# Eight-core hybrid attention encoder: values moved ahead of all projections of a step

## The chip, the cores and the metric

The kernel runs on all 8 cores of one Trainium2 chip. Each core computes 10240 consecutive tokens of the batch with the same program and no exchange between cores. The metric is device time in microseconds of the slowest core.

## What is computed

One layer of an encoder with D = 1024 over ten sequences of 8192 tokens. For each sequence, with weights shared by all:

```
h    = rms_norm(x, g_pre) * (1 + scale) + shift          # shift, scale, gate from the conditioning vector
qa, ka, va, za, qb, kb, vb, zb, ga, gb = split(h @ w_in)
oa   = neighbourhood_attention(qa, ka, va, rpb) * silu(za)      # 8 heads, grid 64 wide, window 8 x 16
ob   = sliding_window_attention(qb, kb, vb, sink) * silu(zb)    # 8 heads, 2 key heads, |t - s| <= 128
y    = (sigmoid(ga) * (oa @ w_pa) + sigmoid(gb) * (ob @ w_pb)) @ w_out
out  = x + gate * rms_norm(y, g_post)
```

## The kernel before

**Blocks and steps.** A core owns 10240 tokens, 20 blocks of 512 (`n_tb` = 20, block number k from 0). `work_order(n_tb)` writes one flat list of items, `order`, and every engine's program (`pe_prog`, `act_prog`, `dve_prog`, `pool_prog`, `sp_prog`) walks that same list and issues its own part of each item, in order. So the list alone sets the order of each queue; semaphores do the rest.

A block has 28 steps: `na_steps` gives 16 of neighbourhood attention (two halves of the heads, eight each), `sw_steps` 12 of sliding window attention (four query tiles, three key tiles each). A step issues the item ("qk", step), the scores: matmuls with 64 rows of keys as weights (L565 neighbourhood, L572 sliding window) into the one score tile S. ScalarE takes Exp of S into one of three PT buffers (L806); the next scores wait for it. DVE multiplies PT by a table (L867, L863, L855, L858 neighbourhood; L843, L837, L840 sliding window). The values, item ("pv", step), follow LAG = 2 steps later: eight matmuls of 65 columns with PT as weights and VA or VB moving (L600 and L611), summed in one of two tiles OB0 and OB1.

**Units in OB.** Each unit of OB is summed over several steps and then finished by an item ("fin", ...) on DVE: reciprocal of the sum of weights (L896 or L909, for sliding window after an addition of the sink, L904) and the division (L886) into oabN or oabS. A sliding window fin finishes two units, the last of a half of the neighbourhood part has two fins. `unit_free` in `values` makes TensorE wait, before the first matmul of a unit, until the unit that used this tile before, two back, is divided (semaphore `s_oab`). A fin stands in the list right behind the values that complete it (`fin_after`), a "turn" (transpose of the divided tile on TensorE, L545, then multiplication by the gate on DVE, L1049 and L1052) one step later.

**Projections.** Everything else on TensorE is a fill: T (transposes of the normalized input, L535, emptied by ScalarE, L759), KA, QA, QB, KB (emptied by ScalarE), VB and VA (emptied by DVE, L993 and L1000), Z (Tanh on ScalarE, L784, then DVE, L1008), G (Tanh on ScalarE), P (L680, emptied by DVE, L1017; its second half is followed by an addition on GpSimd, L1117), Y (L690; square on ScalarE, L794, multiplication on DVE, L1027). Fills rotate through four banks MM0 to MM3; a fill waits until the one four before it is emptied (`bank_of`). All of a block's fills stand in one list `fills`, each with a weight (P 0.5, T 0.3, all others 1), and in step si the planner places them up to `goal`, the share (si + 1)/28 of the total. Before, it does so in two portions: up to halfway to the goal behind the scores (called A in what follows), and the rest behind the values, the fins and the turns (called B). A fill goes only if `ready` allows: P not while a turn of its own block waits, Z not while one of an earlier block waits, T from step 12, KA and QA from step 15, VA from step 18.

**Y and res.** Y of block k-1 come last among the fills of block k, two in a step, in steps 24 to 27. Behind the second Y of a tile, the last loop of `work_order` inserts ("res", ...), the final scaling and the addition of x on DVE (L1036): two items later, or ahead of the next Y if that comes first. GpSimd then stores the tile, and behind the second res of a block loads xr for its fourth tile; res of that tile waits for this load.

**Queues.** SP loads the weights of each unit of projections as soon as the unit four back is used up (`load_unit`), ScalarE's queue the input tiles, GpSimd's xr and y.

Of the kernel before, what the change touches and what calls it, by code (L numbers as in the profile page):

```python
# [42 lines left out]
def na_steps(k):  # L43
    return [(k, 0, hh, y) for hh in range(2) for y in range(8)]


def sw_steps(k):
    return [(k, 1, t, y) for t in range(4) for y in range(3)]


def weight(item):
    return {"P": 0.5, "T": 0.3}.get(item[0], 1.0)


def z_items(k, zi):
    return [("Z", k, zi, t) for t in range(4)]


def h_items(k):
    out = []  # L60
    for fc in range(8):
        out += [("G", k, fc, 0), ("G", k, fc, 1), ("P", k, fc, 0), ("P", k, fc, 1)]
    return out


def out_items(k):
    return [("Y", k, t, half) for t in range(4) for half in range(2)]


def norm_items(j):  # L70
    out = [("X", j, 0), ("X", j, 1)]
    for t in range(4):
        out += [("NS", j, t), ("NC", j, t)]
        if t + 2 < 4:
            out.append(("X", j, t + 2))
    return out


def four(what, k):
    return [(what, k, i) for i in range(4)]  # L80


def work_order(n_tb):
    order = []
    order += norm_items(0) + [("tables", 12), ("tables", 13), ("tables", 14)] + norm_items(1)
    order += four("T", 0) + four("KA", 0) + four("T", 1) + four("KA", 1)
    order += [("X", 2, 0), ("X", 2, 1)]
    work = four("VA", 0) + four("VA", 1) + [("KB", 0), ("VB", 0), ("KB", 1), ("VB", 1)] + four("QA", 0)
    for i, item in enumerate(work):
        order.append(item)  # L90
        if 1 <= i <= 12:
            order.append(("tables", i - 1))
    lagging = []
    turns = []

    def fin_after(s):
        k, kind, x, y = s
        if kind == 0:
            if y % 2 == 1:
                order.append(("fin", k, 0, x, y // 2))  # L100
            if y == 7:
                order.append(("fin", k, 0, x, 4))
            if x == 1 and y in (3, 5, 7):
                turns.append([2, ("turn", k, 0, y // 2)])
            if x == 1 and y == 7:
                turns.append([2, ("turn", k, 0, 0)])
        elif y == 2:
            order.append(("fin", k, 1, x, 0))
            turns.append([2, ("turn", k, 1, x)])

    def value_step():
        s = lagging.pop(0)
        order.append(("pv",) + s)
        fin_after(s)

    for k in range(n_tb):
        st = na_steps(k) + sw_steps(k)
        fills = [("KB", k + 1), ("VB", k + 1)] if k > 0 else []
        fills += four("QB", k) + z_items(k, 0)
        hs = h_items(k - 1) if k > 0 else []  # L120
        more = k + 2 <= n_tb
        tr = four("T", k + 2) if more else []
        zs = z_items(k, 1)
        fills += hs + tr[0:2]
        for i in range(3):
            fills += zs[i:i + 1] + tr[i + 2:i + 3]
        fills += zs[3:4]
        if k + 1 < n_tb:
            fills += four("QA", k + 1)
        if more:  # L130
            fills += four("KA", k + 2) + four("VA", k + 2)
        fills += out_items(k - 1) if k > 0 else [("gate", 0, 0), ("gate", 0, 1)]
        norms = {}
        if more:
            for t in range(4):
                norms.setdefault(1 + 3 * t, []).append(("NS", k + 2, t))
                norms.setdefault(2 + 3 * t, []).append(("NC", k + 2, t))
                nxt = (k + 2, t + 2) if t < 2 else (k + 3, t - 2)
                if nxt[0] <= n_tb:
                    norms.setdefault(3 + 3 * t, []).append(("X",) + nxt)  # L140
        total = sum(weight(f) for f in fills)
        done = 0.0
        n_na = 16

        def ready(f, si):
            if f[0] == "P" and any(w[1][1] == f[1] for w in turns):
                return False
            if f[0] == "Z" and any(w[1][1] < f[1] for w in turns):
                return False
            if f[0] == "T" and si < 12:  # L150
                return False
            return not (f[0] in ("KA", "QA") and si < n_na - 1 or f[0] == "VA" and si < n_na + LAG)

        def turns_go():
            while turns and turns[0][0] <= 0 and not any(f[0] == "Z" and f[1:3] == turns[0][1][1:3] for f in fills):
                order.append(turns.pop(0)[1])

        for si, s in enumerate(st):
            order.append(("qk",) + s)
            lagging.append(s)  # L160
            order += norms.get(si, [])
            goal = total * (si + 1) / len(st)
            half = (done + goal) / 2
            while fills and done + weight(fills[0]) / 2 < half and ready(fills[0], si):
                done += weight(fills[0])
                order.append(fills.pop(0))
            if len(lagging) > LAG:
                value_step()
            for w in turns:
                w[0] -= 1  # L170
            turns_go()
            while fills and done + weight(fills[0]) / 2 < goal and ready(fills[0], si):
                done += weight(fills[0])
                order.append(fills.pop(0))
        order += fills
    last = h_items(n_tb - 1)
    for i in range(LAG):
        value_step()
        order.append(last.pop(0))
    order += [w[1] for w in turns] + last + out_items(n_tb - 1)  # L180

    out = []
    due = None
    for item in order:
        if due and (due[0] == 0 or item[0] == "Y"):
            out.append(due[1])
            due = None
        elif due:
            due[0] -= 1
        out.append(item)  # L190
        if item[0] == "Y" and item[3] == 1:
            due = [2, ("res", item[1], item[2])]
    out.append(due[1])
    return out
# [100 lines left out]
def build(n_tb):  # L295
    assert n_tb % 4 == 0
    n_own = n_tb * 4
    order = work_order(n_tb)
    C = Counts(order, n_tb)
    nc = bass.Bass("TRN2", target_bir_lowering=False)  # L300
# [1025 lines left out]
```

## Time and profile before

| | |
|---|---|
| runs shown | 2672.95 us (median of 3), 2663.5 and 3041.84 |
| profiled execution | 2662.01 us, its span 2660.5 on the slowest core |
| spans of the 8 cores | 2632.1 to 2660.5 us |
| TensorE, matmuls | 2520.3 us busy |
| DVE | 1466.8 us busy |
| ScalarE | 1341.9 us busy |
| GpSimd | 445.1 us busy |

The span is from the first to the last instruction of a core. Busy times are unions of the instructions of an engine; a matmul's end is modelled, and consecutive matmuls overlap, so TensorE's share says how seldom it is empty and not how fast it is. In a view of waits an engine stands with its tile and line, then what released it, the idle time in all, how often, and the longest.

### The profile page before, as it was taken

To read this page: it belongs to the slowest core of one execution; us is meant where nothing else is said; L and a number is where in the kernel's file an instruction comes from. 1 tells how busy PE (TensorE), PEld (TensorE's weight loads), DVE (VectorE), ACT (ScalarE), POOL (GpSimd) and SP (SyncE) were. 2 spreads that over 40 slices of the span, in tenths; PEclk is the share of its full clock that TensorE was granted. 3 is DMA by queue.
4 is the path that set the end of the run, shared out by engine and by line. 5 is a ranking of instruction groups with operands and counts; after the bars stand their busy time and mean duration, and the time that the engine had idled before them with its cause. 6 is when DMAs were issued, how large, how long until landed. Compare 5 with 4: busy or idle time off the path is not lost.

```text
span 2660.5 us, 57768 instructions; the slowest of 8 cores (2632.1 to 2660.5 us)
## 1 busy us (share of the span) xinstructions
PE 2520.3 (95%) x18764; PEld 1349.7 (51%) x19080; DVE 1466.8 (55%) x2799; ACT 1341.9 (50%) x2180; POOL 445.1 (17%) x672
## 2 busy tenths in 40 slices
PE   5766999999999999999999999999999999999997
PEld 1332455564555554555645555545556446556443
DVE  1452454666655556665555566655456665554773
ACT  3351555555555555555555555555555555555442
POOL 0010212111121212121211112121212121111122
PEclk8887999999999999999999999999999999999999
DMA  9798645455554636364555555463636455544444
GB/s 259 170 215 130 204 147 197 155 187 169 173 184 159 211 138 217 138 217 153 197 167 175 171 179 182 160 207 135 230 126 217 152 190 173 179 171 162 160 166 143
DMA packets 90669, 469.70 MB, mean 177 GB/s; under 512 B 10936, under 2 KB 10936, under 8 KB 67792
## 3 DMA queue, kind: packets, MB, share of 16 engines
q1 hardware_dynamic: 53760, 322.84, 36.3%
q0 software_dynamic: 24528, 99.10, 13.6%
q10 hardware_dynamic: 12096, 44.05, 4.8%
q8 instruction: 168, 2.75, 0.4%
q14 instruction: 117, 0.96, 0.1%
HBM read 432.36 MB, written 57.18 MB: 184 GB/s over the span
## 4 chain that ended last, share of the span: by engine, by line
PE 85%; DMA 5%; issue 3%; DVE 3%; ACT 2%; another core or an unknown queue 1%; POOL 0%; SPq 0%; DVEq 0%; ACTq 0%; POOLq 0%
PE MM L519 28%; PE MM L524 13%; PE MM L680 11%; PE MM L690 8%; PE MM L509 6%; PE MM L502 6%; PE S L565 3%; PE OB L600 3%; PE S L572 2%; PE OB L611 2%; DMA wbuf<-bf_QA 1%; ACT PT L806 1%; PE MM L535 1%; PE MM L545 1%; DMA xs<-xe 1%
## 5 line engine op out<-in xcount | busy, mean ns | idle before, releaser
L519 PE MATMUL MM<-hT,wbuf 128*128 128x512 bf16 x3447 | 826.6, 381 | 22.8 <-DMA wbuf<-bf_QA 8.6
L806 ACT ACTIVATE PT<-S 128x1024 bf16<-128x1024 f32 (+1 forms) x560 | 539.3, 963 | 311.1 <-PE S L572 185.8
L784 ACT ACTIVATE th<-MM 128x512 f32<-128x512 f32 x480 | 288.9, 602 | 484.6 <-PE MM L519 340.0
L519 PEld LDWEIGHTS MM<-hT,wbuf 128*128 128x128 bf16 x3584 | 323.6, 98 | 381.6 <-issue 54.9
L524 PE MATMUL MM<-hT,wbuf 128*128 128x256 bf16 x3072 | 367.4, 273 | 1.8 <-ACT hT L759 1.8
L524 PEld LDWEIGHTS MM<-hT,wbuf 128*128 128x128 bf16 x3072 | 288.3, 98 | 53.7 <-issue 18.9
L1117 POOL TENSOR_TENSOR mT<-m 128x512 bf16<-128x512 f32 x160 | 203.4, 1271 | 637.5 <-DVE m L1017 570.0
L680 PE MATMUL MM<-oT,wbuf 128*128 128x512 bf16 x1203 | 296.7, 381 | 7.5 <-issue 3.0
L690 PE MATMUL MM<-wbuf,mT 128*128 128x512 bf16 x1222 | 295.9, 379 | 5.8 <-DVE t L1027 2.1
L843 DVE TENSOR_TENSOR PT<-PT,TS 128x1024 bf16<-128x1024 bf16 x230 | 166.0, 722 | 242.9 <-ACT PT L806 242.7
L1017 DVE SCALAR_TENSOR_TENSOR m<-th,MM 128x512 f32<-128x512 f32 x320 | 214.5, 685 | 105.5 <-PE MM L680 103.0
L867 DVE TENSOR_TENSOR PT<-PT,TN 128x768 bf16<-128x768 bf16 (+1 forms) x160 | 111.6, 698 | 222.1 <-ACT PT L806 221.2
L509 PE MATMUL MM<-hT,wbuf 128*128 128x512 bf16 x816 | 197.8, 386 | 31.2 <-ACT hT L759 16.3
L690 PEld LDWEIGHTS MM<-wbuf,mT 128*128 128x128 bf16 x1280 | 114.5, 98 | 133.9 <-issue 18.7
L794 ACT ACTIVATE ysq<-MM 128x512 bf16<-128x512 f32 x160 | 95.6, 597 | 166.4 <-PE MM L690 162.7
L680 PEld LDWEIGHTS MM<-oT,wbuf 128*128 128x128 bf16 x1280 | 112.2, 98 | 127.6 <-issue 19.8
L502 PE MATMUL MM<-wbuf,hT 128*128 128x512 bf16 x652 | 152.8, 383 | 15.7 <-DMA wbuf<-bf_VA 14.4
L1008 DVE SCALAR_TENSOR_TENSOR sz<-th,MM 128x512 bf16<-128x512 f32 x160 | 109.8, 686 | 94.8 <-ACT th L784 93.7
L600 PEld LDWEIGHTS OB<-VA,PT 128*128 128x128 bf16 x2560 | 123.3, 98 | 65.2 <-issue 12.7
L863 DVE SCALAR_TENSOR_TENSOR PT<-PT,small,TN 128x768 bf16<-128x768 bf16 (+1 forms) x80 | 96.2, 1203 | 94.2 <-ACT PT L806 94.2
L1126 POOL TENSOR_SCALAR small<-small 128x1 f32<-128x1 f32 x80 | 25.3, 316 | 729.4 <-ACT ysq L794 728.0
L1027 DVE TENSOR_TENSOR t<-MM,GG 128x512 f32<-128x512 f32 x160 | 110.2, 690 | 62.5 <-ACT ysq L794 56.2
(102 smaller groups left out, 2550.6 us busy)
## 6 DMA issues: line engine op xcount, KB each, us to landing
wbuf<-bf_H SPq DMA_DIRECT2D x160, 768.0 KB, 6.0
xs<-xe ACTq DMA_DIRECT2D x84, 512.0 KB, 7.1
xr<-xe POOLq DMA_DIRECT2D x80, 512.0 KB, 5.6
wbuf<-bf_OUT SPq DMA_DIRECT2D x40, 1024.0 KB, 5.8
y<-xr POOLq DMA_DIRECT2D x80, 512.0 KB, 4.0
wbuf<-bf_QA SPq DMA_DIRECT2D x19, 1024.0 KB, 6.8
wbuf<-bf_KA SPq DMA_DIRECT2D x19, 1024.0 KB, 6.0
wbuf<-bf_VA SPq DMA_DIRECT2D x19, 1024.0 KB, 6.0
```

The costliest lines, as they stand in the source:

```text
L502: m = e.matmul(bank[:, :], lhsT=lhs(kc), rhs=w[:, kc, :], start=(kc == 0), stop=(kc == 7))
L509: m = e.matmul(bank[:, :], lhsT=w[:, kc, c0:c0 + 128], rhs=hT[:, kc, o:o + 512], start=(kc == 0), stop=(kc == 7))
L519: m = e.matmul(bank[:, :], lhsT=w[:, kc, c0:c0 + 128], rhs=hT[:, kc, o:o + 512], start=(kc == 0), stop=(kc == 7))
L524: m = e.matmul(bank[:, a:a + 256], lhsT=w[:, kc, c0:c0 + 128], rhs=block_tokens(k, kc, a, a + 256), start=(kc == 0), stop=(kc == 7))
L600: m = e.matmul(OB[u % 2][:, j * 65:(j + 1) * 65], lhsT=pt[:, (j % 2) * 2 + j // 2, q:q + 128], rhs=VA[:, (k + g) % 2, b, 4 * x + j, :], st ...
L680: m = e.matmul(bank[:, :], lhsT=w[:, pi * 4 + c, 256:384], rhs=oT[:, k % 2, pi * 4 + c, :], start=(c == 0), stop=(c == 3))
L690: m = e.matmul(bank[:, :], lhsT=mT[:, kc, t * 128:(t + 1) * 128], rhs=w[:, kc, :], start=(kc == 0), stop=(kc == 7))
L784: e.activation(out=th[:, i % 2, :], in_=bank[:, :], func=AF.Tanh, scale=0.5).then_inc(s_th, 1)
L806: e.activation(out=pt, in_=sc, func=AF.Exp).then_inc(s_exp, 1)
L843: e.tensor_tensor(out=pt, in0=pt, in1=TS[:, y, :], op=ALU.mult).then_inc(s_p, 1)
L1017: e.scalar_tensor_tensor(out=m12[:, pi, :], in0=th[:, i % 2, :], scalar=1.0, in1=bank[:, :], op0=ALU.add, op1=ALU.mult).then_inc(s_m, 1)
L1117: e.tensor_tensor(out=mT[:, fc, :], in0=m12[:, 0, :], in1=m12[:, 1, :], op=ALU.add).then_inc(s_mT, 1)
```

## The change

The first portion is removed: behind the scores and the norm items of a step come at once the values of the step two back, with fins and turns, and then all fills of the step up to its goal. The loop that placed the second portion is unchanged and now places all.

```diff
@@ -160,10 +160,6 @@
             lagging.append(s)
             order += norms.get(si, [])
             goal = total * (si + 1) / len(st)
-            half = (done + goal) / 2
-            while fills and done + weight(fills[0]) / 2 < half and ready(fills[0], si):
-                done += weight(fills[0])
-                order.append(fills.pop(0))
             if len(lagging) > LAG:
                 value_step()
             for w in turns:
```

## Rows read from the trace of the kernel before

**Rows 1.** The page, part 1: busy us, share of the span, instructions

```profile
PE 2520.3 (95%) x18764; PEld 1349.7 (51%) x19080; DVE 1466.8 (55%) x2799; ACT 1341.9 (50%) x2180; POOL 445.1 (17%) x672
```

**Rows 2.** Stretches: 200 to 225 and 1000 to 1500 us

```profile
core 0: us, PE busy (x) PEld busy (x) DVE busy (x) ACT busy (x) POOL busy (x), PEclk, DMA share, GB/s
200.00:225.00 25.00, 11.89 (x82) 5.99 (x84) 6.69 (x15) 6.44 (x8) 0.00 (x0) 0.70 1.01 137
...
1000.00:1500.00 500.00, 494.01 (x3769) 266.50 (x3831) 293.16 (x561) 267.08 (x436) 88.82 (x134) 1.00 0.54 179
```

**Rows 3.** Waits between 260 and 2560 us

```profile
DVE xr L1036 <- DMA xr<-xe: 51.8, 18, 6.0
...
PE OB L600 <- DVE oabS L886: 2.3, 2, 1.2
```

**Rows 4.** Timeline, TensorE, block 9: start us, us, what; scores and what follows

```profile
1265.07 0.39 PE L565 MATMUL S<-QA,KA 64*128 64x256 bf16 x4
1265.39 1.90 PE L519 MATMUL MM<-hT,wbuf 128*128 128x512 bf16 x8
...
1318.41 0.39 PE L572 MATMUL S<-QB,KB 64*128 64x512 bf16 x2
1318.73 1.07 PE L535 MATMUL MM<-idb,xn 128*128 128x128 bf16 x16
```

**Rows 5.** Timeline of block 9, steps 7 and 8

```profile
1280.85 0.56 DVE L867 TENSOR_TENSOR PT<-PT,TN 128x768 bf16<-128x768 bf16 x1 [4.04 <-ACT PT L806]
...
1282.52 0.18 DVE L896 RECIPROCAL small<-OB 128x4 f32<-128x4 f32 x1
...
1282.81 0.42 DVE L886 TENSOR_TENSOR oabN<-OB,small 128x256 bf16<-128x256 f32 x1
1283.34 0.34 PE L565 MATMUL S<-QA,KA 64*128 64x192 bf16 x4
```

**Rows 6.** Timeline of block 9, steps 26 and 27

```profile
1364.69 0.69 DVE L843 TENSOR_TENSOR PT<-PT,TS 128x1024 bf16<-128x1024 bf16 x1 [0.15 <-ACT PT L806]
...
1365.30 1.28 DVE L1036 SCALAR_TENSOR_TENSOR xr<-t,small,xr 128x1024 f32<-128x1024 f32 x1
...
1366.84 0.39 PE L572 MATMUL S<-QB,KB 64*128 64x512 bf16 x2
...
1367.29 0.22 DVE L904 TENSOR_TENSOR small<-OB,small 128x4 f32<-128x4 f32 x2
...
1367.83 0.76 DVE L886 TENSOR_TENSOR oabS<-OB,small 128x256 bf16<-128x256 f32 x2
...
1368.90 0.41 PE L611 MATMUL OB<-VB,PT 128*128 128x65 bf16 x8
```

**Rows 7.** Timeline of block 9, steps 0 to 2

```profile
1253.72 1.28 DVE L1036 SCALAR_TENSOR_TENSOR xr<-t,small,xr 128x1024 f32<-128x1024 f32 x1 [3.04 <-DMA xr<-xe]
...
1255.52 0.55 DVE L867 TENSOR_TENSOR PT<-PT,TN 128x768 bf16<-128x768 bf16 x1
...
1256.53 0.76 DVE L886 TENSOR_TENSOR oabS<-OB,small 128x256 bf16<-128x256 f32 x2
...
1256.57 0.39 PE L565 MATMUL S<-QA,KA 64*128 64x256 bf16 x4
```

**Rows 8.** Timeline of block 9, steps 17 and 18

```profile
1325.50 0.69 DVE L843 TENSOR_TENSOR PT<-PT,TS 128x1024 bf16<-128x1024 bf16 x1 [1.50 <-ACT PT L806]
...
1326.11 0.68 DVE L1008 SCALAR_TENSOR_TENSOR sz<-th,MM 128x512 bf16<-128x512 f32 x1
...
1327.05 0.39 PE L572 MATMUL S<-QB,KB 64*128 64x512 bf16 x2
...
1327.74 0.43 DVE L886 TENSOR_TENSOR oabN<-OB,small 64x256 bf16<-64x256 f32 x1
```

**Rows 9.** Timeline of block 9, step 9: GpSimd and DVE together

```profile
1288.46 1.26 POOL L1117 TENSOR_TENSOR mT<-m 128x512 bf16<-128x512 f32 x1 [3.82 <-DVE m L1017]
...
1288.85 1.29 DVE L867 TENSOR_TENSOR PT<-PT,TN 128x768 bf16<-128x768 bf16 x1 [0.55 <-ACT PT L806]
```

## The prediction, made before the changed kernel ran

> **What bounds the kernel now.** The page first: TensorE is busy 2520.3 us of 2660.5 [rows 1]. Next the stretches: from 1000 to 1500 us it is busy 494.01 of 500 us, DVE 293.16, so the steady part is TensorE's own work; from 200 to 225 us, in block 0, it works only 11.89 of 25 us and the DMA share is 1.01, so there weights arriving set the pace [rows 2]. Then the waits between 260 and 2560 us: the value matmuls waited for a division 2.3 us in all, two times [rows 3]. So there is nothing to win by earlier values: hardly any wait is left to remove. The question is whether the new order makes waits.
>
> Numbering: a block has 28 steps, 0 to 15 neighbourhood, 16 to 27 sliding window. Step n issues scores n, projections, values of step n-2. An opening is a value step that starts a new unit in OB; it needs the division of the unit two back in the count. Openings stand in steps 2, 4, ... 16 and 18, 21, 24, 27, 12 in a block, and the division that they need belongs to values issued one step before.
>
> **What the change does to the order.** The projections of a step go up to the same goal as before, the conditions in `ready` don't bind in the first half (the first Z, P, T, QA, KA and VA come due later than their steps allow), so each step keeps the same items. Only the order in the step changes: before scores, A, values, divisions, turns, B; after scores, values, divisions, turns, A, B. A is mostly 8 matmuls. Nothing is added or removed: same instructions, same DMAs. ScalarE has no instruction for values, divisions or turns, so its own order stays. DVE's order does change: divisions and turns ahead of A's evictions. SP's queue has none of the moved items; its weight loads wait for the last projection of a unit, which ends where it did, or later by one group of values (0.42 us) if it is in A. On GpSimd and DVE one thing shifts: "res" is placed two items behind Y's second half, counting every item. It used to stand behind the next scores, ahead of the first Y of A; now it stands behind scores and values, so ahead of the divisions.
>
> **TensorE's own time.** Score matmuls use 64 rows, all others 128. From the start of scores to the next matmul 0.32 us pass, into a 128-column transpose (1318.41 to 1318.73) as into a 512-column projection (1265.07 to 1265.39) [rows 4]. Two halves of 256 or one of 512 columns are about 0.22 of it (eight projection matmuls of 512 last 1.90 us and one alone 0.39, so (1.90 - 0.39) / 7 = 0.22 from start to start), so some 0.10 us is a change of shape that follows scores whatever comes next. Before, A paid it; now the values pay it. I take the difference as 0. The bounds: minus 0.10 x 560 steps = -56 us if values hid it, plus 56 if they paid it twice. I take 0 since the two kinds of successor in the trace agree to 0.01 us.
>
> The Trainium skill (TensorE: Matmul & The Clock Gate, Step-by-step: what each phase is for) says that a weight load is pulled ahead of running matmuls only if their row groups don't conflict or it goes to the spare weights. By that rule values behind scores, which hold all 128 rows, would expose their first load as projections do; the trace agrees with an exposed 0.10 us.
>
> **Waits for weighed scores.** Values n-2 need the multiplication of step n-2. In step 7 of block 9 it ended at 1280.85 + 0.56 = 1281.41 [rows 5], and its values wait for no earlier than step 9, two step lengths of 4 us on. Values come 1.7 us earlier (the length of A); read over all steps of the steady blocks the room now is at least 5.7 us, so 4 are left. Cost 0. The Exp's wait for a free PT buffer can only get shorter.
>
> **Waits for divisions, the real term.** For each opening: weighing ends, the division takes its time, and values are wanted 0.1 us behind the next scores instead of 1.7 us behind.
>
> Ordinary case, steps 7 to 8 of block 9 [rows 5]: weighing ends 1281.41; the division lasts from 1282.52 to 1282.81 + 0.42 = 1283.23, 0.71 us; with values already done it would start at 1281.5 and end at 1282.2. The values of step 8 are wanted at 1283.34 + 0.34 + 0.1 = 1283.8. Room 1.6 us, cost 0. Reading all openings this way, nine of the twelve have room of 0.2 to 2 us, with exceptions that sum to 1 us at step 6, 1.5 at step 10 and 2 at steps 21 and 24: 4 us in all.
>
> Step 27 [rows 6]: weighing ends 1364.69 + 0.69 = 1365.38. Now res comes first: it ends at 1366.58. The divisions of two units take 1.30 us (1367.29 to 1367.83 + 0.76 = 1368.59), so they end at 1367.9. Values are wanted at 1366.84 + 0.39 + 0.1 = 1367.3. Late by 0.6; four matmuls (0.13) can go when the first half is divided, so 0.45 to 0.5. It is the same in blocks 1 to 18, and the last block, whose steps are shorter, gives 2.8: 18 x 0.5 + 2.8 = 12 us.
>
> Step 2 [rows 7]: res of the last tile waits for its xr load, then VB, weighing, divisions, which end at 1256.53 + 0.76 = 1257.29; nothing of A stands between, so they come no earlier than now. Values are wanted at 1256.57 + 0.39 + 0.1 = 1257.06: late by 0.3 with the way to TensorE. The wait for the load was 3.0 us there; over the trace it is 51.8 us in 18, the longest 6.0 [rows 3]. Lateness is about that wait less 2.7, and 1.2 more in the blocks that begin or end a fourth of four (their weighing is longer). Place by place, 18 blocks, the lateness sums to 21 us. The load is issued behind res in step 26, which stays where it is, while TensorE now loses 0.5 us in step 27; so 0.6 (with the 0.13) come off each that has as much: 12.6 us.
>
> Step 18 [rows 8]: weighing ends 1325.50 + 0.69 = 1326.19, late since ScalarE empties the T ahead of its Exp; two divisions would follow, twice 0.71 and a little, to 1327.65; now a Z (1326.11) stands between and they end at 1327.74 + 0.43 = 1328.17. Wanted at 1327.05 + 0.39 + 0.1 = 1327.54. Late by 0.2 in most blocks, 0.6 to 1.0 in each fourth; less the 0.13, plus 0.1 for T behind values: 5.5 us.
>
> Block 0: TensorE waits for weights there; values that stood behind such a wait now go before it (five times 0.42 us gained), openings lose some 0.9 each where no load is awaited. Bounds -2 and +9; I take 0, as the DMA share of 1.01 in [rows 2] says that a load ends last.
>
> Later evictions of A cost 0: each bank is needed again four projections later, some 7 us, and DVE has 40% idle. If that cover went, Tanh and the next Exp would follow late, as below.
>
> **Sum.** 12 + 12.6 + 5.5 + 4 = 34, less some 3 us that openings waited already in step 2: +31 us. On the profiled execution (2662.0, of which the span 2660.5): 2693. The runs shown are 2663.5 and 2672.95 (one of 3041.84 set aside); with 2662.0 their middle is 2666, so I forecast 2697 us, its own range 2675 to 2718.
>
> **Rivals.**
> No change, 2666 us: DVE reaches the divisions sooner than I reckon, for instance since Exp starts sooner. For: room is within 0.6 us of enough at steps 18 and 27. Against: weighing at step 27 began 0.15 us behind its Exp, so DVE isn't late there, the chain is; nothing makes it shorter.
> Not slower but faster, 2641 us: the first weight load of values is hidden behind scores, -56 +31 = -25 us. Place: scores to values, 560 times; it decides from about 0.055 us saved per step. Against: 0.32 us into either kind in the trace; no row shows values right behind scores, so it stays open.
> More waits, 2712 us: GpSimd's add of mT slows weighing. In block 9 it ran from 1288.46 for 1.26 us and the 768-column multiplication that began inside it took 1.29 instead of 0.56 us [rows 9, 5]. Evictions of A now come 0.7 us later, so such adds move towards the next weighing; at steps 6 and 10, whose room is 0.2 to 0.3 us, 0.4 us each in 19 blocks make +15 on top of +31.
> The Trainium skill (SBUF — State Buffer, SBUF: two separate sides) says that the port pair of DVE and GpSimd is an exclusive lock held for the whole instruction; the trace agrees in that case.
> The worst, 2731 us: the load behind step 2 doesn't stay put (+9), block 0 pays (+9), adds cost 15: +64, over 2%.
> The change not doing what it says (items moving to other steps) would need a `ready` that binds; I see none: below 2 in 100.
>
> **How the numbers follow.** Chances: forecast 0.55, no change 0.17, faster by hidden loads 0.11, slowed weighing 0.11, the worst 0.06. A measurement of this kernel can tell about 2% from no change, so the bounds are 2619 and 2726. Slower by over 2%: the worst and a part of the slowed weighing and of my own error, 0.11. Faster by over 2% needs more than hidden loads give: 0.03. Within 2%: 0.86. The range reaches from below the forecast to hidden loads in part and up to the worst: 2650 to 2732.
>
> **What would show it.** Right: in the waits, TensorE's OB matmuls wait for oabS and oabN some 30 us more than now, nearly all in steps 2, 18 and 27; DVE shows res ahead of the divisions in step 26; scores to values stays 0.32 us or less by the shorter score matmul; TensorE's busy time is as before. Wrong: scores to values at 0.22 us; waits at the other openings; Exp waiting for PT or Tanh for m; longer weighing in the multiplications' groups.

## The result, and the profile after

The changed kernel is slower: the ratio to the kernel before is 1.018, with a 95% interval from 1.014 to 1.022; so a loss is clear, and whether it is over or under 2% is not. On the middle that the prediction used, 2666 us, that is 2714 us (2703 to 2726), against 2697 forecast. The median of its own six runs is 2733.48 us and that of the kernel before 2668.22; in some runs of both the cores of one die had a lower granted clock and were slower, and these runs are left out of the ratio. In the profiled executions the spans of the eight cores rose from 2632.1 to 2660.5 us to 2680.2 to 2709.8 us, 45.7 us in the mean. The profiled execution of the changed kernel took 2711.36 us.

All lines of the code behind the change lie four lower: L600 is now L596, L611 L607, L886 L882, L1036 L1032, L1049 L1045.

The page, part 1, of the slowest core, now core 1, and the stretch from 1000 to 1500 us of the steady part, core 1 in the kernel before and then in the changed one, in the columns of [rows 1] and [rows 2]:

```profile
PE 2553.4 (94%) x19080; PEld 1349.0 (50%) x19080; DVE 1459.9 (54%) x2799; ACT 1350.1 (50%) x2180; POOL 439.8 (16%) x672
```

```profile
1000.00:1500.00 500.00, 499.05 (x3834) 266.78 (x3833) 293.81 (x561) 267.00 (x437) 89.41 (x134) 1.00 0.53 179
```

```profile
1000.00:1500.00 500.00, 494.18 (x3747) 262.40 (x3746) 285.42 (x549) 265.75 (x429) 85.22 (x128) 1.00 0.51 174
```

By the page TensorE is as full as before, 94% where it was 95%. But [rows 1] and [rows 2] are of core 0, whose trace of before lacks 316 of 19080 matmul records, so TensorE's busy time there is too low by about 1%, and set against it the stretch of the changed kernel (494.18 against 494.01 us) seems to show no loss. The traces of core 1 have all records in both kernels. There TensorE was idle for 0.95 us of the 500 before and is idle for 5.82 now, at a granted clock of 1.00 in both. So TensorE lost about 1% of this stretch to waits. The waits between 260 and 2560 us show where (core 0, whose records lack 304; core 1, with all of them, shows the same waits of TensorE within 0.1 us, but for the 1.1 us for oabN at L596; engine, tile and line, what released it; idle us, times, longest):

```profile
PE MM L531 <- DVE oT L1045: 12.5, 18, 1.2
...
PE OB L607 <- DVE oabS L882: 7.2, 19, 0.5
...
PE OB L607 <- DVE oabN L882: 3.5, 8, 0.5
...
DVE xr L1032 <- DMA xr<-xe: 1.2, 2, 0.8
...
PE OB L596 <- DVE oabN L882: 1.1, 2, 0.7
PE OB L596 <- DVE oabS L882: 1.1, 1, 1.1
```

The second, third, fifth and sixth are the waits of openings that the prediction named, 12.9 us together. They count only the idle time behind the modelled end of the matmul before, so the step lengths below show more. The first, the largest, is one that it priced at nothing: the transposes T (L531) wait for a bank that DVE's multiplication of a turn (L1045) empties. And DVE's wait for xr, 51.8 us in [rows 3], is all but gone.

A sharper reading takes the length of each step, from the end of its scores to the end of the next scores. The mean over blocks 1 to 18, core 0, in us:

| step | before | after | difference | predicted |
|---|---|---|---|---|
| 2 | 4.63 | 4.37 | -0.26 | +0.7 less 0.2 |
| 6 and 10 together | 9.11 | 9.24 | +0.13 | about +0.1 |
| 16 | 4.00 | 4.84 | +0.83 | 0 |
| 17 | 4.87 | 4.60 | -0.27 | 0 |
| 18 | 4.60 | 5.07 | +0.47 | +0.3 |
| 27 | 4.31 | 5.15 | +0.84 | +0.5 |
| all 21 others | | | within 0.02 each | 0 |

The same in stretches, mean of the eight cores: up to the first scores 128.7 to 129.2 us, blocks 0 and 1 244.7 to 252.2, blocks 2 to 18 2091.8 to 2125.0 (+33.2), block 19 97.9 to 101.7 (+3.8), the end, up to TensorE's last matmuls, 65.9 to 66.6. Blocks 0 and 1 spread over 238.5 to 256.9 us from core to core before and 243.9 to 274.0 after.

**Step 27**, block 9, core 0, timeline (start us, us, what), which answers to [rows 6]:

```profile
1381.72 1.28 DVE L1032 SCALAR_TENSOR_TENSOR xr<-t,small,xr 128x1024 f32<-128x1024 f32 x1
...
1382.92 0.23 DVE L900 TENSOR_TENSOR small<-OB,small 128x4 f32<-128x4 f32 x2
...
1383.26 0.39 PE L568 MATMUL S<-QB,KB 64*128 64x512 bf16 x2
1383.46 0.76 DVE L882 TENSOR_TENSOR oabS<-OB,small 128x256 bf16<-128x256 f32 x2
...
1384.03 0.61 PE L607 MATMUL OB<-VB,PT 128*128 128x65 bf16 x8 [0.38 <-DVE oabS L882]
...
1384.61 0.38 PE L541 MATMUL MM<-idb,oabS 128*128 128x128 bf16 x4
```

The order on DVE is the predicted one, res, then divisions. They end at 1384.22, 0.96 us behind the start of the scores; the forecast was 1.04. But the way back to TensorE is longer than I took it. Taken singly, the first division ends at 1383.89 and the values start at 1384.03; the second ends at 1384.22 and the other four values start at 1384.37. That is 0.15 us each time, as in all 44 matmul waits for a division in this trace of core 0. So the group of eight takes 0.61 us, not the 0.41 of [rows 6], because its second half waits again. From scores to the turn behind the values it took 1.35 us, where 0.32 + 0.27 would do without waits.

**Step 16**, block 9, core 0:

```profile
1333.95 0.39 PE L568 MATMUL S<-QB,KB 64*128 64x512 bf16 x2
...
1334.54 0.39 PE L541 MATMUL MM<-idb,oabN 128*128 128x128 bf16 x4
1334.76 1.06 PE L531 MATMUL MM<-idb,xn 128*128 128x128 bf16 x16
...
1335.62 1.15 DVE L839 TENSOR_TENSOR PT<-PT,TS 128x1024 bf16<-128x1024 bf16 x1 [0.81 <-ACT PT L802]
1335.65 1.89 PE L515 MATMUL MM<-hT,wbuf 128*128 128x512 bf16 x8
1336.69 1.26 DVE L1045 TENSOR_TENSOR oT<-MM,sz 128x256 bf16<-128x256 bf16 x2
1338.10 0.61 PE L531 MATMUL MM<-idb,xn 128*128 128x128 bf16 x8 [0.56 <-DVE oT L1045]
```

The banks are taken in the order turn, T, T, Z, T. The third T needs the bank four back, the turn's. Only two short T (0.44 us each) and one Z lie between, so DVE, still weighing until 1336.77, empties it at 1337.95, and T starts 0.15 us behind. Before, the order was T, T, turn, Z, T, and the bank four back was the first T's, long empty. The wait of 12.5 us in 18 times above is this one, 0.69 us a block. Step 17 gives 0.27 us back, so steps 16 and 17 together lose 0.56.

**Scores to values** takes 0.32 us. The scores of step 16 above start at 1333.95 and the values behind them at 1334.27; wherever the sliding window's scores precede neighbourhood values it is 321 to 323 ns, as into a projection before. So the rival in which the first weight load of the values is hidden behind the scores didn't come.

### The profile page after: what moved, and what is told of

The parts are those of the page before. It is cut to its first block, busy times and chain, and to the rows that moved or that the text cites. A ratio compares the mean times of both kernels' runs of the same rounds, so it can differ in the third digit from the quotient of the medians.

```text
span 2709.8 us, 58084 instructions; the slowest of 8 cores (2680.2 to 2709.8 us)
## 1 busy us (share of the span) xinstructions
PE 2553.4 (94%) x19080; PEld 1349.0 (50%) x19080; DVE 1459.9 (54%) x2799; ACT 1350.1 (50%) x2180; POOL 439.8 (16%) x672
## 4 chain that ended last, share of the span: by engine, by line
PE 87%; DVE 3%; issue 3%; ACT 2%; another core or an unknown queue 2%; DMA 2%; POOL 0%; DVEq 0%; SPq 0%; ACTq 0%; POOLq 0%
PE MM L515 27%; PE MM L520 12%; PE MM L676 10%; PE MM L686 7%; PE MM L505 7%; PE MM L498 5%; PE OB L596 4%; PE S L561 3%; PE OB L607 3%; PE S L568 2%; PE MM L541 2%; PE MM L659 1%; ACT PT L802 1%; PE MM L531 1%
## 5 line engine op out<-in xcount | busy, mean ns | idle before, releaser
L780 ACT ACTIVATE th<-MM 128x512 f32<-128x512 f32 x480 | 287.8, 600 | 517.2 <-PE MM L515 332.2
L515 PEld LDWEIGHTS MM<-hT,wbuf 128*128 128x128 bf16 x3584 | 337.1, 98 | 400.6 <-issue 34.9
L520 PE MATMUL MM<-hT,wbuf 128*128 128x256 bf16 x3072 | 357.8, 273 | 0.0
L520 PEld LDWEIGHTS MM<-hT,wbuf 128*128 128x128 bf16 x3072 | 294.5, 98 | 41.7
L676 PE MATMUL MM<-oT,wbuf 128*128 128x512 bf16 x1280 | 308.4, 379 | 1.0 <-DVE oT L1048 1.0
L686 PE MATMUL MM<-wbuf,mT 128*128 128x512 bf16 x1280 | 289.2, 379 | 0.8 <-POOL mT L1113 0.8
L1013 DVE SCALAR_TENSOR_TENSOR m<-th,MM 128x512 f32<-128x512 f32 x320 | 214.6, 686 | 110.2 <-PE MM L676 108.2
L686 PEld LDWEIGHTS MM<-wbuf,mT 128*128 128x128 bf16 x1280 | 120.3, 98 | 134.2 <-issue 1.3
L676 PEld LDWEIGHTS MM<-oT,wbuf 128*128 128x128 bf16 x1280 | 119.1, 98 | 123.6 <-issue 1.2
L596 PE MATMUL OB<-VA,PT 128*128 128x65 bf16 x2560 | 139.8, 196 | 7.2 <-DVE oabN L882 6.0
```

Source lines behind the costliest of these rows:

```text
L515: m = e.matmul(bank[:, :], lhsT=w[:, kc, c0:c0 + 128], rhs=hT[:, kc, o:o + 512], start=(kc == 0), stop=(kc == 7))
L520: m = e.matmul(bank[:, a:a + 256], lhsT=w[:, kc, c0:c0 + 128], rhs=block_tokens(k, kc, a, a + 256), start=(kc == 0), stop=(kc == 7))
L596: m = e.matmul(OB[u % 2][:, j * 65:(j + 1) * 65], lhsT=pt[:, (j % 2) * 2 + j // 2, q:q + 128], rhs=VA[:, (k + g) % 2, b, 4 * x + j, :], st ...
L676: m = e.matmul(bank[:, :], lhsT=w[:, pi * 4 + c, 256:384], rhs=oT[:, k % 2, pi * 4 + c, :], start=(c == 0), stop=(c == 3))
L686: m = e.matmul(bank[:, :], lhsT=mT[:, kc, t * 128:(t + 1) * 128], rhs=w[:, kc, :], start=(kc == 0), stop=(kc == 7))
L780: e.activation(out=th[:, i % 2, :], in_=bank[:, :], func=AF.Tanh, scale=0.5).then_inc(s_th, 1)
```

## The experiments

Two theories stood against each other: the loss is made of four waits that can be taken away one by one, or values right behind scores cost something in every step. Times are ratios to the kernel before, with intervals where there are enough runs; step lengths are means over blocks 1 to 18 from the profiled execution, with the core named, and times of blocks 2 to 18 are means of the eight cores, against 2091.8 us before. None of the kernels leaves out a part of the computation.

**Turns back where they were.** The values stay first, the turns wait until half of the projections are placed:

```diff
             if len(lagging) > LAG:
                 value_step()
+            half = (done + goal) / 2
+            while fills and done + weight(fills[0]) / 2 < half and ready(fills[0], si):
+                done += weight(fills[0])
+                order.append(fills.pop(0))
             for w in turns:
```

> Values and divisions directly behind the scores as in the change, but turns back where they were, behind half of the projections. Theory of the waits: in step 16 the banks are taken in the order T0, T1, turn, Z, T2 again, so T2 no longer waits for the turn's multiplication; steps 16 and 17 together fall from +0.56 us against before to about +0.1, steps 18 and 27 keep +0.5 and +0.85. That is 18 x 0.5 = 9 us less than the changed kernel, ratio to before about 1.014. Rival, the cost lies in values behind scores in every step: no difference to the changed kernel, 1.018, and step 16 keeps its length.

Measured 1.0107 (1.0083 to 1.0131). Step 16 is 4.00 us again, step 17 4.75, step 18 5.15, step 27 5.11 (core 0); blocks 2 to 18 take 2113.9 us, 11.1 less than the changed kernel's, where 9 were expected. That the ratio fell below the expected 1.014 lies at the start: blocks 0 and 1 took 241.4 us in this execution, where the changed kernel's took 252.2. Step 16 of block 9, core 0:

```profile
1308.39 1.06 PE L535 MATMUL MM<-idb,xn 128*128 128x128 bf16 x16
...
1310.54 1.28 DVE L1049 TENSOR_TENSOR oT<-MM,sz 128x256 bf16<-128x256 bf16 x2
1311.23 0.61 PE L535 MATMUL MM<-idb,xn 128*128 128x128 bf16 x8
```

T starts at 1311.23 while DVE still works on the turn until 1311.82: it no longer uses that bank. So turns ahead of all projections, with the bank wait that they make, are worth 11 us of the 33 in blocks 2 to 18.

**Res behind the divisions.** In the changed kernel res is held back until values, divisions and turns are placed:

```diff
-        if due and (due[0] == 0 or item[0] == "Y"):
+        if due and (due[0] <= 0 and item[0] not in ("pv", "fin", "turn") or item[0] == "Y"):
```

> The changed kernel with res held back on DVE until values, divisions and turns of the step are placed. Theory of the waits: the divisions of step 26 end 1.28 us earlier, 0.3 us before the next scores end, so step 27 falls back from 5.16 to about 4.32 us, 18 x 0.85 = 15 us less plus one or two in the last block; ratio to before about 1.012. res itself comes later by 1.3 us, its load of xr too, so the wait in step 2 could come back: at most 0.7 us a block, 12 us. Rival, the cost lies in every step: no difference, 1.018.

Measured 1.0276 (1.026 to 1.0291): slower than the changed kernel. Step 27 did what was expected, 4.30 us. Step 2 went from 4.37 to 6.87 us (core 4) and 6.51 (core 0), some three times the 12 us that I allowed for it. The waits of core 4:

```profile
DVE xr L1032 <- DMA xr<-xe: 59.1, 18, 7.0
...
PE OB L596 <- DVE oabS L882: 32.1, 18, 4.5
```

and steps 1 and 2 there in one block:

```profile
1271.76 1.28 DVE L1032 SCALAR_TENSOR_TENSOR xr<-t,small,xr 128x1024 f32<-128x1024 f32 x1 [3.23 <-DMA xr<-xe]
1272.96 0.69 DVE L989 CAST VB<-MM 128x512 bf16<-128x512 f32 x1
1273.57 0.55 DVE L863 TENSOR_TENSOR PT<-PT,TN 128x768 bf16<-128x768 bf16 x1
1273.89 0.39 PE L561 MATMUL S<-QA,KA 64*128 64x256 bf16 x4
...
1274.57 0.76 DVE L882 TENSOR_TENSOR oabS<-OB,small 128x256 bf16<-128x256 f32 x2
1275.15 0.62 PE L596 MATMUL OB<-VA,PT 128*128 128x65 bf16 x8 [0.86 <-DVE oabS L882]
```

DVE stands at res of tile 3 for 3.2 us until its xr lands; VB, the weighing and the divisions queue behind, and TensorE stands with them. This is the wait that I had predicted for step 2. In the changed kernel it was covered in two ways. In step 27 TensorE lost 0.85 us, DVE and the load did not; and the load of the fourth tile's xr landed 5.9 us after its issue (17 loads on each core, mean of the eight cores), where it takes 8.4 us here and 8.0 in the kernel before.

**Both together.** 

> Turns behind half of the projections and res behind the divisions, together; values and divisions stay directly behind the scores. Theory of the waits: the two savings add, 9 + 15 = 24 us less than the changed kernel, ratio to before about 1.009; step 18 (+0.5 us) is what is left in the steady blocks. Rival, the cost lies in every step: 1.018.

Measured 1.0218 (1.0203 to 1.0233). Steps 16 and 27 are cured, 4.00 and 4.30 us, step 2 takes 6.10 us (core 0), blocks 2 to 18 2138.7 us. The savings didn't add, because the cure of step 27 opens step 2.

**Values first in 25 of 28 steps.** Steps 16, 18 and 27 keep half of the projections ahead, as before:

```diff
+            keep = si in (16, 18, 27)
+            half = (done + goal) / 2
+            while keep and fills and done + weight(fills[0]) / 2 < half and ready(fills[0], si):
+                done += weight(fills[0])
+                order.append(fills.pop(0))
             if len(lagging) > LAG:
                 value_step()
```

> Values, divisions and turns ahead of all projections in 25 of the 28 steps; steps 16, 18 and 27 in the order of the kernel before. Theory of the waits: those 25 steps cost 0.13 us a block (steps 6 and 10), so 2.4 us and some 2 to 4 in the last block, ratio to before 1.000 to 1.003. Rival, the cost lies in every step: 25 of 28 parts of it stay, 1.016. Rival, the start in block 0 (values ahead of awaited weights): all of that part stays, up to 1.005.

Measured 1.0053 (1.0033 to 1.0074), beyond the first range and far from 1.016. Steps 16, 18 and 27 are 4.00, 4.62 and 4.30 us. The rest is step 2 again, which the expectation had left out: 4.89 us on core 0 and 5.36 on core 4, where it was 4.63 and 4.37, for 2099.4 us in blocks 2 to 18, 7.6 more than before. Here the turns too stand first in 25 steps. The start doesn't pay: blocks 0 and 1 took 240.4 us against 244.7.

**Res of tile 3 out of the way.** To the kernel with both cures, res of the fourth tile is held until step 2 is placed (not in the last two blocks):

```diff
+        last = due and due[1][2] == 3 and due[1][1] < n_tb - 2
-        if due and (due[0] <= 0 and item[0] not in ("pv", "fin", "turn") or item[0] == "Y"):
+        if due and (item[0] == "qk" and item[1:] == (item[1], 0, 0, 3) if last else
+                    due[0] <= 0 and item[0] not in ("pv", "fin", "turn") or item[0] == "Y"):
```

> Values and divisions directly behind the scores in all steps, turns behind half of the projections, res of tiles 0 to 2 behind the divisions, and res of tile 3 held until step 2 is placed. Theory: the 1.5 to 2.5 us that step 2 lost once step 27 was cured come from DVE standing at res of tile 3 until its xr has landed, with the divisions of step 1 behind it; with res of tile 3 out of the way step 2 falls to its old 4.37 us and step 27 stays at 4.30. Left are step 18 with +0.5 and steps 6 and 10 with 0.13, so 11 us and 3 to 4 in the last block: ratio to before 1.004 to 1.007. Rival, values behind scores make step 2 late by themselves: step 2 stays at 5.9 us or more and the ratio at 1.02.

Measured 1.0046 (1.0026 to 1.0066). Step 2 takes 4.37 us, step 27 4.30, step 16 4.00; left are step 18 (5.15) and 0.13 in steps 6 and 10. Blocks 2 to 18 take 2101.8 us, 10.0 more than before. A fourth xr buffer, the more direct cure, was not tried.

**And step 18 in its old order.** Values, divisions and turns of step 18 stand where they stood in the kernel before; in all other steps the values and divisions come first and the turns behind half of the projections. 

> As the kernel just above, but in step 18 values and divisions stay behind half of the projections. Theory: this takes away the last large wait, step 18 falls from 5.15 to 4.62 us; values directly behind scores then cost 0.13 us a block and some 3 us in the last block, ratio to before 0.999 to 1.003 with values first in 27 of 28 steps. Rival, values first cost something in every step or in the start of the program: above 1.008.

Its lowest run is 2648.59 us against 2645.18 of the kernel before; there is no interval, but the steps speak: step 18 4.62 us, blocks 2 to 18 2092.6 us, 0.8 more than before. The fairer measure is the kernel before with the same res, which follows: against its 2090.7 us it is 1.9 more, about the 0.13 us a block of steps 6 and 10. Block 19 takes 100.8 us instead of 97.2. So with values first in 27 of 28 steps some 2 of the 33 us are left in blocks 2 to 18, and 3.6 us in the last block. "In every step" is refuted.

**The kernel before with res of tile 3 held.** 

> The kernel before with only one change: res of tile 3 is held until step 2 is placed. Theory: TensorE waited almost nowhere for it, so at most the 3 us that openings waited in step 2 go: ratio 0.998 to 1.001. If the wait of DVE at res of tile 3 (up to 50 us in all) had cost TensorE something in the order before, the ratio would be 0.99 or less.

Its lowest run is 2643.43 us against 2645.18; there is no interval. Blocks 2 to 18 take 2090.7 us on all cores (2090.6 to 2090.8), against 2090.6 to 2095.6 before: what DVE waited for xr cost TensorE 1 us in the mean and 5 us on core 0, whose wait was the longest.

**The opposite move.** Values, divisions and turns behind all projections of the step:

```diff
-            if len(lagging) > LAG:
-                value_step()
-            for w in turns:
-                w[0] -= 1
-            turns_go()
             while fills and done + weight(fills[0]) / 2 < goal and ready(fills[0], si):
                 done += weight(fills[0])
                 order.append(fills.pop(0))
+            if len(lagging) > LAG:
+                value_step()
+            for w in turns:
+                w[0] -= 1
+            turns_go()
```

> The opposite move: values, divisions and turns behind all projections of a step instead of behind half of them. Theory: what costs is the time that an opening leaves to the division ahead of it; here the distance from one value step to the next is the same 4 us but nothing stands between values and the next scores, so divisions start 1.7 us later on DVE, behind all evictions, and openings come 1.7 us later as well; no new wait, ratio 0.998 to 1.004. Rival, the middle place is the only good one since short matmuls want long ones on both sides: +0.1 us in every step, 1.02.

Measured 1.0065 (1.0039 to 1.0091), above the range. The steady part is as expected: in blocks 2 to 18 each step is within 0.08 us (step 19 +0.07, step 17 +0.05), 2092.2 us in all (+0.4). In the profiled execution the excess isn't in block 19 either (95.7 us, 2.2 less). Blocks 0 and 1 took 239.7 to 258.6 us by core, and the slowest core, core 6, is the one with 258.6; the mean span of the eight cores, 2642.3 us, is that of before, 2642.8. So in this execution the slowest core lost its time at the start. Whether that makes the 0.65% of the other runs isn't shown.

**Step 2 alone, step 27 alone.** The kernel before with `keep = si != 2`, then with `keep = si != 27`, in the form above.

> The kernel before with values, divisions and turns directly behind the scores in step 2 alone. Theory: with step 27 in its old order nothing holds TensorE back while the xr of tile 3 is loaded, so DVE waits for it as in the kernel before (20 to 55 us in all) and step 2 is late by 0.5 to 1.1 us a block, 9 to 20 us over blocks 2 to 18; all other steps keep their length to 0.02 us. If step 2 keeps its 4.37 us, the lateness that I predicted there was wrong in itself and not only covered by step 27.

In one execution blocks 2 to 18 took 2097.3 us in the mean, 5.5 more than before, 2092.0 to 2105.8 by core; on core 0 step 2 took 5.21 us instead of 4.63. So the predicted lateness is real when step 27 doesn't cover it, though at 5.5 us in the mean smaller than 9, and it differs between cores as the load does. Core 0, where DVE waited 41.1 us for xr, took 15 us more than the 2090.7 of a kernel without that wait; core 4, where DVE waited 20.6 us, took 2.

> The kernel before with values first in step 27 alone. Theory: step 27 takes 5.1 us instead of 4.32 in every block, 17 x 0.8 = 14 us over blocks 2 to 18, and all other steps keep their length to 0.02 us; the wait of DVE for the xr of tile 3 shrinks from up to 50 us to below 15, since the load has 0.8 us more and starts further ahead of the weights. Rival, the wait of step 27 comes from the crowd of evictions that the whole new order makes: below 4.6 us.

In one execution step 27 takes 5.91 us, +1.59 on cores 0 and 4 and so twice what I expected; blocks 2 to 18 2117.7 us, +25.9; in these blocks all other steps are within 0.02 us but step 2 of core 0, which loses its wait. DVE's wait for xr is gone on both cores, as expected. Block 9, core 0:

```profile
1361.33 1.28 DVE L1037 SCALAR_TENSOR_TENSOR xr<-t,small,xr 128x1024 f32<-128x1024 f32 x1
1362.71 0.69 DVE L1028 TENSOR_TENSOR t<-MM,GG 128x512 f32<-128x512 f32 x1
1362.87 0.39 PE L573 MATMUL S<-QB,KB 64*128 64x512 bf16 x2
1363.32 0.22 DVE L905 TENSOR_TENSOR small<-OB,small 128x4 f32<-128x4 f32 x2
...
1363.86 0.76 DVE L887 TENSOR_TENSOR oabS<-OB,small 128x256 bf16<-128x256 f32 x2
1364.43 0.61 PE L612 MATMUL OB<-VB,PT 128*128 128x65 bf16 x8 [1.17 <-DVE oabS L887]
```

Step 26 has its old order here, so an eviction of Y (1362.71, 0.69 us) stands between res and the divisions. I had taken the 0.85 us of the changed kernel without asking what its new place for the divisions gives. It shows the other half of the change: moving the divisions of step 26 ahead of A gave back some 0.75 of the 1.6 us that step 27's values lost.

## Why the prediction held, and where it didn't

- **The kind of loss: held.** No work is added, 21 of 28 steps keep their length to 0.02 us, the loss is openings and one bank wait. Its size, +31 us, was put too low: 45.7 us in the profiled executions, 1.018 x 2666 - 2666 = 48 in the runs. That it came near is in part luck: step 2 was put at least 9.6 us too high and steps 16 and 17 some 10 us too low, and these two errors nearly cancel.
- **Scores into values 0.32 us, cost 0: held** (321 to 323 ns), and with it the rival of hidden loads falls. By the rule of the Trainium skill quoted in the prediction (TensorE: Matmul & The Clock Gate, Step-by-step: what each phase is for), a weight load is pulled ahead of running matmuls when the row groups don't conflict or when it goes to the background weight buffer. The 0.32 us agree with a load that isn't pulled ahead of the scores; that this rule is the reason isn't shown here.
- **Values waiting for weighed scores: held**, there is no such wait.
- **The signs named in advance: most came, one against.** Res stands ahead of the divisions, scores to values is 0.32 us, and weighing takes as long as before (649 ns for 768 columns in both, in the mean). But the value matmuls' waits for divisions rose from 2.3 to 12.9 us in the view, not by 30, and none of it is in step 2. And a sign of being wrong appeared: Tanh waited for m, `ACT th L780 <- DVE m L1013: 45.9, 18, 3.0` where it was `4.0, 2, 2.6`. Eleven of these waits stand in step 14, which kept its 4.32 us, so they cost TensorE nothing; with the turns back in their place (the first experiment) the eleven are gone.
- **Step 27, mechanism right, term too small.** 0.5 us forecast, 0.84 to 0.85 measured. DVE was 0.08 us earlier than forecast, so the error is in the other two terms. The forecast wants values 0.39 + 0.1 = 0.49 us behind the start of the scores, where its own [rows 4] show 0.32; and it gives the way from a division to TensorE nothing here, where it is 0.15 us and the group meets it twice. With these two its own end of the divisions gives 1.04 + 0.15 - (0.32 + 0.13) = 0.74 us.
- **Step 2: failed as a term of this kernel.** 12.6 us forecast less 3, and none measured: the step got 0.26 us shorter on core 0. The forecast let TensorE's delay in step 27 count against the lateness once, 0.6 us, and kept the load's own time fixed. But res of tile 3 no longer waited (1.2 us instead of 51.8 in all on core 0): the load also landed sooner, 5.9 us after its issue instead of 8.0 in the mean of all cores. The next unit of weights was issued some 2.6 us behind it instead of 1.35. Over all kernels the two go together, but not without exception: with the weights at most 1.35 us behind, the load took 7.6 to 9.8 us in the mean, with 2.35 us or more 5.9 to 6.2, yet in the opposite move, with 1.59, only 5.9. So that the weights slow it stays open. The term also rests on the worst core: DVE waited 51.8 us for xr on core 0 but 16 to 20 us on cores 2, 4 and 7. The mechanism is there: it came back at +1.5 to +2.5 us a block where step 27 was cured, and in part with step 2 moved alone.
- **Step 18, mechanism right.** +0.3 forecast; 0.55 measured with the bank wait out of the way, 0.53 of it gone when step 18 alone keeps its order.
- **Banks, cost 0: failed.** "Each bank is needed again four projections later, some 7 us" is true where all four are long. In step 16 the turn moved ahead of two short T, and only these and a Z now lie between it and the T that takes its bank: 0.69 us of wait a block, some 0.6 in steps 16 and 17 together, 11 us in blocks 2 to 18, the largest term that was put at nothing.
- **Steps 6 and 10: mechanism right, too large.** They cost 0.07 and 0.06 us a block, 2.3 us over 18 blocks, and steps 21 and 24 kept their length, where the forecast took 4 us (its own terms, 1 + 1.5 + 2, make 4.5). The 0.4 us each of the slowed weighing rival didn't come.
- **Block 0 at 0: open.** Blocks 0 and 1 took 7.5 us more in the mean, but they differ by 18 to 30 us between cores in one execution, and in eight of the ten experiments they took less than before's 244.7. Of block 1, 1.6 us are the same steps' waits: on the cores where it is shortest it went from 122.6 to 124.2 us.
- **Items staying in their steps, and res moving ahead of the divisions: held.** `work_order` of the two kernels puts the same items in every step, res aside.
- **The bounds of 2619 and 2726 us** are 2% either side of 2672.95 us, while the forecast stands on 2666; the difference decides nothing here.

No version with values moved beats the kernel before. Its steady part already runs with hardly a wait. Values first with all cures and step 18 left alone comes to within 1 us of it in blocks 2 to 18, and to within 2 us of the same kernel with res held.

## What to carry to other kernels

Where an engine is full and another order can't remove work, an order can only lose; price it by asking of every consumer how late its producer may be, per step and not on average, and count the signal's way back from a row where the engine truly waited. When items of different length share rotating buffers, a reordering changes who stands how many places back: list the rotation at the short items. And a delay can shield a later wait from a slow load, so curing waits one at a time can make the kernel slower until the last of the chain is cured too.

## What the runs showed of the hardware that was not expected

From the end of a division on DVE to the first matmul that waited for it 0.15 us pass (146 to 147 ns in 44 waits of the changed kernel, core 0), and a group of eight matmuls of 65 columns that waits again in its middle takes 0.61 us instead of 0.41. A 512 KB load issued from GpSimd's queue at the same place of a block landed 5.9 us after its issue in the mean of the changed kernel and 8.0 us in the kernel before, and between 6.9 and 9.0 us by core in one execution of the latter.
